# Decode's expert lists spread by TensorE products, and decode's probabilities in a zeroed layout 32 columns wide

### What does this kernel compute?

```python
o_a = nsa_attention(q_a, gate_a, nsa_full, win_ctx, q_pos0, win_pos0, cmp_pe, cmp_w, bias_a)
o_b = moba_attention(q_b, moba_full, q_pos0, bias_b)      # each ends in p @ v
y_a = jnp.einsum('btn,nd->btd', o_a, w_branch_a)
y_b = jnp.einsum('btn,nd->btd', o_b, w_branch_b)
mix = jnp.einsum('btd,de->bte', g_merge[:, :, 0] * y_a + g_merge[:, :, 1] * y_b, w_out)
h = layer_norm(DN_ALPHA * x + mix, ln1_g, ln1_b)
f = peer_ffn(h.reshape(B * T, D_MODEL), peer_wq, peer_keys, peer_u, peer_v)
y = layer_norm(DN_ALPHA * h + f, ln2_g, ln2_b)

# peer_ffn: 8 heads, 16 experts of 16,384 for each token and head, D_MODEL = 1024
fs, fpos = lax.top_k(cand, PEER_TOPK)
eidx = jnp.take_along_axis(cidx, fpos, axis=-1)
g = jax.nn.softmax(fs, axis=-1)
act = jax.nn.gelu(jnp.einsum('nd,nhkd->nhk', xb, u_tab[eidx]), approximate=False)
return jnp.einsum('nhk,nhkd->nd', g * act, v_tab[eidx])
```

### What was edited?

It does four things. The 64-row lists of the samples are spread on DVE to a matrix of 64 by 128 (one block for each sample, zero elsewhere) and multiplied with a head mask, which gives the 128 by 8 layout in PSUM; two DVE copies bring them to `eidx_s` and `gk_s`. The hidden rows are repeated by a product with a 0/1 matrix and two ScalarE copies. The three DRAM tensors and their DMAs go; the scores' round trip `s_scr` stays.

Decode's probabilities are kept as [page, sample, 32] with a sample's 8 rows at place 8 x (b mod 4) and zeros elsewhere, so four samples accumulate in the 32 partitions of one PSUM strip. The zeros are written by GpSimd memsets (5,376 columns), in place of two DVE memsets of PSUM. DVE masks and TensorE's `add_own` adds once for four samples. The MoBA probabilities are transposed by a product with a permutation matrix of 64 columns.

`big[:, 12288:16384]` now holds probabilities, so the second half of the output weights, which goes there, is loaded after the last value product.

```diff
-            sp.wait_ge(win_mm, 1)
-            load_out(1)
-
             sp.wait_ge(od_mm, NB)
             load_out(0)
+            load_out(1)
...
-            sp.wait_ge(h_sb, 3)
-            sp.dma_start(h_scr, x_n[0:NB, 2, :]).then_inc(hs_out, 16)
-            sp.wait_ge(hs_out, 16)
-            sp.dma_start(h_rep, h_scr.unsqueeze(1).broadcast_to([NB, TOPK, D])).then_inc(hrep_in, 16)
...
-            sp.wait_ge(nm_sb, FOUND_S)
-            sp.dma_start(g_scr.rearrange("b (h k) -> (b h) k", h=NH), gk[0:ROWS_S, 2, 0:TOPK]).then_inc(gs_out, 16)
-            sp.dma_start(e_scr.rearrange("b (h k) -> (b h) k", h=NH), eidx[0:ROWS_S, 2, 0:TOPK]).then_inc(es_out, 16)
-            sp.wait_ge(gs_out, 16)
-            sp.wait_ge(es_out, 16)
-            with nc.allow_non_contiguous_dma(reason="a small re-layout"):
-                for h in range(NH):
-                    sp.dma_start(gk_s[:, h:h + 1], g_scr.rearrange("n (h k) -> n k h", h=NH)[:, :, h:h + 1]).then_inc(gks_in, 16)
-                    sp.dma_start(eidx_s[:, h:h + 1], e_scr.rearrange("n (h k) -> n k h", h=NH)[:, :, h:h + 1]).then_inc(eis_in, 16)
...
             for b in range(NB):
                 load_values(pool, (1, 3), b)
+                if b == 1:
+
+                    pool.memset(big[:, 2626:3906], 0.0).then_inc(padz_sb, 1)
+                    pool.wait_ge(win_mm, 1)
+                    pool.memset(big[:, 12288:16384], 0.0).then_inc(padz_sb, 1)
...
-                    pool.wait_ge(eis_in, 16 * NH)
+                    pool.wait_ge(lists_sb, 1)
                     fetch_turn(SAMPLE_TURN, 2, eidx_s[:, :])
...
-            heads(0, ITEM_HEADS, 7)
+            for q in range(GROUPS):
+                head_group(0, 6, q)
+                if q == 1:
+                    act.wait_ge(hrep_mm, 1)
+                    for c in range(2):
+                        nc.scalar.copy(h_rep[:, c * 512:(c + 1) * 512], ps[:, 2 + c, :]).then_inc(hrep_sb, 1)
...
             for g in range(NPG):
-                last = tp(ps[:, 7 * (g // 4), (g % 4) * P:(g % 4 + 1) * P], pm[:, g * P:(g + 1) * P], ident)
+                last = mm(ps[:, 7, g * ROWS:(g + 1) * ROWS], pm[:, g * P:(g + 1) * P], cst[:, C_PERM:C_PERM + ROWS], start=True, stop=True)
...
+            def add_own(half):
+
+                pe.wait_ge(od_sb, half + 1)
+                mm(ps[0:4 * NB, 2, 0:P], cst[:, C_ZJ + 16 - 16 * half:C_ZJ + 48 - 16 * half], sel_n[:, half, :], start=half == 0, stop=half == 1)
+                mm(ps[0:NB, 3, :], cst[:, C_ZE + 4 - 4 * half:C_ZE + 12 - 4 * half], sel_m[:, half, :], start=half == 0, stop=half == 1).then_inc(oc_mm, 1)
+                if half == 0:
...
             for b in range(NB):
-                rb = slice(b * 8, (b + 1) * 8)
-                moba, nsa = 4 + 2 * (b % 2), 5 + 2 * (b % 2)
-                strip = [slice(k * STRIP, k * STRIP + 8) for k in range(STRIPS)]
-                if b < 2:
-
-                    pe.wait_ge(strips_zero, b + 1)
-                else:
-
-                    pe.wait_ge(od_sb, b - 1)
+                half, i = divmod(b, 4)
+                moba, nsa = 4 + 2 * half, 5 + 2 * half
+                strip = [slice(k * STRIP, (k + 1) * STRIP) for k in range(STRIPS)]
...
-                        mm(ps[strip[k], moba, :], pTm[:, g, rb], held[:, g, 0:512], start=first == 0, stop=first > 0, tile_position=(0, k * STRIP))
+                        mm(ps[strip[k], moba, :], pTm[:, g, b, :], held[:, g, 0:512], start=i == 0 and first == 0, stop=i == 3 and first > 0,
+                           tile_position=(0, k * STRIP))
...
-                if b:
-                    add_own(b - 1)
+                if b == 5:
+                    add_own(0)
                 for i in MRG_BEHIND[b]:
                     merge_gate(i)
-            add_own(NB - 1)
-
-            pe.wait_ge(od_sb, NB)
+            add_own(1)
...
+            def sample_lists():
+
+                pe.wait_ge(sel_sb, 1)
+                pe.wait_ge(hrep_sb, 2)
+                for i in range(2):
+                    last = mm(ps[:, 2, i * NH:(i + 1) * NH], spread[:, i, :], cst[0:ROWS_S, C_HM:C_HM + NH], start=True, stop=True)
+                last.then_inc(lists_mm, 1)
...
+            pe.wait_ge(sc0_sb, 16)
+            pe.wait_ge(sc_sb, 32)
+            for c in range(2):
+                last = mm(ps[:, 2 + c, :], cst[0:NB, C_MM:C_MM + 512:4], x_n[0:NB, 2, c * 512:(c + 1) * 512], start=True, stop=True)
+            last.then_inc(hrep_mm, 1)
             with pe.Fori(ITEM_HEADS, 7) as h:
...
                     add_rows(1, h, q)
+                    if h == 1 and q == 0:
+                        sample_lists()
...
-            v.memset(ps[:, 4:6, :], 0.0).then_inc(strips_zero, 1)
+            def into_strips(to, of):
+
+                for i in range(4):
+                    own.loose(v.tensor_copy(to.rearrange("p (a i r) -> p a i r", i=4, r=STRIP)[:, :, i, i * 8:(i + 1) * 8],
+                                            of.rearrange("p (a i r) -> p a i r", i=4, r=8)[:, :, i, :]))
+
+            dve.wait_ge(padz_sb, 2)
             dve.wait_ge(pmt_mm, 1)
-            for half in range(2):
-                to = pTm[:, 4 * half:4 * half + 4, :].rearrange("p g (b j r) -> p g b j r", b=NB, j=NPAIR)
-                of = ps[:, 7 * half, :].rearrange("p (g j b r) -> p g j b r", g=4, j=NPAIR, r=2)
-                for j in range(NPAIR):
-                    own.loose(v.tensor_copy(to[:, :, :, j, :], of[:, :, j, 0:NB, :]))
+            into_strips(big[:, 12288:14336], ps[:, 7, :])
...
+            def own_columns(half):
+
+                dve.wait_ge(od_mm, 4 * (half + 1))
+                own.loose(TT(sel_n[:, half, :], ps[:, 5 + 2 * half, 0:P], cst[:, C_MN:C_MN + P], ALU.mult))
+                own.loose(TT(sel_m[:, half, :], ps[:, 4 + 2 * half, :], cst[:, C_MM:C_MM + 512], ALU.mult))
+                own.settle()
+                v.engine_nop().then_inc(od_sb, 1)
...
+            for i, of in enumerate((of_sample.ea[0:ROWS_S], gk[0:ROWS_S, 2, 0:TOPK])):
+                own.loose(TT(spread[:, i, :].rearrange("p (n k) -> p n k", n=NB), of.unsqueeze(1).broadcast_to([ROWS_S, NB, TOPK]),
+                             cst[0:ROWS_S, C_SELB:C_SELB + NB].unsqueeze(2).broadcast_to([ROWS_S, NB, TOPK]), ALU.mult))
+            own.settle()
+            v.engine_nop().then_inc(sel_sb, 1)
...
-            steady(1, 1)
-
-            dve.wait_ge(hrep_in, 16)
+            def sample_lists():
+
+                dve.wait_ge(lists_mm, 1)
+                v.tensor_copy(eidx_s[:, :], ps[:, 2, 0:NH]).then_inc(lists_sb, 1)
+                v.tensor_copy(gk_s[:, :], ps[:, 2, NH:2 * NH]).then_inc(lists_sb, 1)
+
+            steady(1, 1, {4: [(sample_lists,)]})
+
+            dve.wait_ge(hrep_sb, 2)
```

More of the change, by code:

```diff
@@ L105 @@
 C_ZJ = C_JS
-C_ZE = C_ZJ + 60
-C_M24 = C_ZE + 15
+C_ZE = C_ZJ + 48
+C_PERM = C_ZE + 12
+C_M24 = C_PERM + ROWS
 C_B24 = C_M24 + 8
@@ L236, in hybrid_layer @@
         pc = big[0:ROWS, 2563:2626]
[L237 to L240, removed]
+        pTm = big[:, 12288:14336].rearrange("p (g b r) -> p g b r", b=NB, r=STRIP)
+        pTs = big[:, 14336:16384].rearrange("p (g b r) -> p g b r", b=NB, r=STRIP)
+        pTw = big[:, 2626:3650].rearrange("p (g b r) -> p g b r", b=NB, r=STRIP)
+        pTc = big[0:NCMP_D, 3650:3906].rearrange("p (b r) -> p b r", r=STRIP)
         sel_m = big[:, 3970:4994].rearrange("p (r c) -> p r c", r=2)
@@ L305, in hybrid_layer @@
         of_prompt, of_sample = Scratch(kv_flat, 2576), Scratch(ring_flat, 0)
+        spread = ring_flat[0:ROWS_S, 1024:1280].rearrange("p (i m) -> p i m", i=2)
         gsum = sb("gsum", [P, 2])
@@ L318, in hybrid_layer @@
         uv_rows = big[:, :].rearrange("p (s c) -> p s c", s=SLOTS)
-        h_scr = nc.dram_tensor("h_scr", (NB, D), F32).ap()
-        g_scr = nc.dram_tensor("g_scr", (NB, P), F32).ap()
-        e_scr = nc.dram_tensor("e_scr", (NB, P), U32).ap()
         s_scr = nc.dram_tensor("s_scr", (NB, NH * 256), F32).ap()
@@ L348, in hybrid_layer @@
         vp_used = [sem(f"vp_used{q}") for q in range(4)]
-        strips_zero = sem("strips_zero")
+        padz_sb = sem("padz_sb")
         qbd_sb, ez_sb, sd_mm = (sem(n) for n in ("qbd_sb", "ez_sb", "sd_mm"))
@@ L357, in hybrid_layer @@
         keys_in, q_sb, sc_mm, sc_sb = (sem(n) for n in ("keys_in", "q_sb", "sc_mm", "sc_sb"))
-        fsub_sb, gexp_sb, e_sb, hs_out, gs_out, es_out, hrep_in, gks_in, eis_in = (
-            sem(n) for n in ("fsub_sb", "gexp_sb", "e_sb", "hs_out", "gs_out", "es_out", "hrep_in", "gks_in", "eis_in"))
+        fsub_sb, gexp_sb, e_sb, hrep_mm, hrep_sb, sel_sb, lists_mm, lists_sb = (
+            sem(n) for n in ("fsub_sb", "gexp_sb", "e_sb", "hrep_mm", "hrep_sb", "sel_sb", "lists_mm", "lists_sb"))
         idx_st, idx_go = sem("idx_st"), sem("idx_go")
@@ L855, in _ @@
                 head_group(1, 1, q)
-            act.wait_ge(gks_in, 16 * NH)
+            act.wait_ge(lists_sb, 2)
             for q in range(TURN_G):
@@ L1136, in _ @@
```

(54 more changed lines are left out.)

### Where does the old version spend its time?

One profiled execution on the slowest core, in us unless ns is written; L12 is line 12 of the kernel. 1 busy time (PEld: TensorE's weight loads), 2 busy tenths in 40 slices (PEclk: granted clock), 3 DMA queues, 4 the chain that ended last, 5 costly groups with the idle time before them and its releaser, 6 DMA issues.

```text
span 1079.6 us, 14164 instructions
## 1 busy us (share of the span) xinstructions
PE 928.7 (86%) x4019; PEld 527.8 (49%) x4019; DVE 619.8 (57%) x1593; ACT 346.6 (32%) x1084; POOL 392.8 (36%) x429
## 2 busy tenths in 40 slices
PE   8999989999999998898998998778757777777775
PEld 6886666665677854455564643223221223322222
DVE  0002266661133879767665776888746677677664
ACT  2223244340001242642433433423312342332432
POOL 3320212222100245553443445445434445445440
PEclk9999999999999999999999999999999999999999
DMA  9984588989984799999999999999979999999994
GB/s 334 327 308 173 210 313 283 311 307 368 351 326 163 287 344 420 416 419 394 415 420 356 400 386 412 421 420 420 415 271 423 422 422 421 422 421 422 420 411 187
DMA packets 76094, 387.61 MB, mean 359 GB/s; under 512 B 11440, under 2 KB 14584, under 8 KB 41912
## 3 DMA queue, kind: packets, MB, share of 16 engines
q0 software_dynamic: 46320, 309.65, 71.2%
q1 hardware_dynamic: 25056, 71.34, 18.5%
q10 hardware_dynamic: 4656, 5.86, 1.5%
HBM read 383.74 MB, written 7.27 MB: 362 GB/s over the span
## 4 chain that ended last, share of the span: by engine, by line
PE 47%; DMA 29%; DVE 8%; issue 8%; ACT 4%; POOL 2%; POOLq 0%; SPq 0%; DVEq 0%; ACTq 0%
DMA big<-peer_uv,idx_r 26%; PE ps L1307 17%; PE ps L890 8%; PE ps L950 4%; PE ps L1198 3%; DVE big L1860 3%; DMA ring<-pack_kv 3%; PE ps L928 3%; POOL big L585 2%; PE ps L1162 2%; PE ps L1271 1%; PE ps L1137 1%; PE ps L1183 1%; ACT wts L784 1%; ACT kv_n L788 1%
## 5 line engine op out<-in xcount | busy, mean ns | idle before, releaser
L1307 PE MATMUL ps<-big,kv_n 128*128 128x512 f32 x1024 | 483.1, 617 | 115.3 <-ACT kv_n L788 115.0
L585 POOL DMA_INDIRECT big<-peer_uv,idx_r x264 | 312.8, 1185 | 356.5 <-PE ps L1307 270.3
L1860 DVE CUSTOM_DVE_ANT_0 big<-big,x_n 128x1024 f32<-128x1024 f32 x256 | 312.1, 1226 | 149.6 <-DMA big<-peer_uv,idx_r 145.9
L1307 PEld LDWEIGHTS ps<-big,kv_n 128*128 128x128 f32 x1024 | 190.2, 195 | 379.9 <-issue 197.1
L778 ACT ACTIVATE gel<-dots 128x2 f32<-128x2 f32 x132 | 26.9, 204 | 365.7 <-DVE dots L1860 365.7
L788 ACT ACTIVATE kv_n<-cst,wts 128x128 f32<-128x128 f32 (+1 forms) x264 | 90.8, 391 | 4.3
L890 PE MATMUL ps<-xT_r,ring 128*128 128x264 f32 x368 | 83.9, 392 | 5.1 <-DMA xT_r<-xT 5.1
L890 PEld LDWEIGHTS ps<-xT_r,ring 128*128 128x128 f32 x368 | 71.1, 194 | 17.5 <-DMA ring<-wall 5.0
L784 ACT ACTIVATE wts<-gk,gel 128x1 f32<-128x1 f32 (+1 forms) x256 | 61.4, 287 | 12.4 <-ACT gel L778 0.4
L1198 PEld LDWEIGHTS ps<-xT_r,ring 128*128 128x128 f32 x512 | 61.2, 191 | 7.4 <-issue 7.4
L1198 PE MATMUL ps<-xT_r,ring 128*128 128x128 f32 (+1 forms) x512 | 64.4, 280 | 0.0
(11 more groups left out here) (346 smaller groups left out, 909.3 us busy)
## 6 DMA issues: line engine op xcount, KB each, us to landing
ring<-wall SPq DMA_DIRECT2D x64, 512.0 KB, 6.6
ring<-pack_kv SPq DMA_DIRECT2D x52, 320.0 KB, 5.0
ring<-pack_kv POOLq DMA_DIRECT2D x44, 320.0 KB, 4.9
big<-pack_cmp POOLq DMA_DIRECT2D x42, 128.0 KB, 3.9
pg_r<-pack_kv SPq DMA_DIRECT2D x16, 320.0 KB, 6.2
pg_r<-pack_kv POOLq DMA_DIRECT2D x16, 320.0 KB, 6.2
big<-peer_uv,idx_r POOLq DMA_INDIRECT x264, 10.5
big<-wall SPq DMA_DIRECT2D x2, 2048.0 KB, 11.6
```

Source lines behind the costliest of these rows:

```text
L585: pool.indirect_dma_start(uv_rows[:, slot, :], None, a["peer_uv"], off).then_inc(uv_in[slot], 16)
L1307: return mm(ps[:, 4 + 2 * tt + c, :], at, row, start=False, stop=stop)
L1860: v.tensor_tensor_reduce(out=uv_rows[:, slot, 0:D], in0=uv_rows[:, slot, 0:D], in1=hrow, scale=1.0, scalar=0.0, op0=ALU.mult, op1=ALU.add, ...
```

### How fast was the old version?

| | |
|---|---|
| time, median of 3 (lowest, highest) | 1086.61 us (1085.20, 1089.31) |
| the profiled execution: time, span | 1081.24 us, 1079.6 us |
| TensorE matmul busy | 928.7 us, 86% |
| DVE busy | 619.8 us, 57% |
| ScalarE busy | 346.6 us, 32% |
| GpSimd busy | 392.8 us, 36% |
| DMA: bytes, mean rate | 387.61 MB, 359 GB/s |
| DMA indirect loads of expert rows (GpSimd's queue, with others) | 309.65 MB, 71.2% of 16 engines' span |
| granted TensorE clock, mean | 0.978 of full |

### What did the forecast say?

From mid-run on, indirect expert-row loads (DMA about 421 GB/s) set the pace; in decode's values, TensorE work counts. 1086.6 - 9 (lists' wait) - 6 (masked sums) + 1 (zeroing) = 1072.5; predicted 1072 us, 1066 to 1078.

### What happened to the run time?

The edit saved 1.5% of the run time.

The kernel after took 1070.03 us (median of 4, 1068.83 to 1070.78), the kernel before 1086.09 us beside it (4 runs, 1085.20 to 1089.31). The ratio is 0.9854, with a 95% interval of 0.9829 to 0.9878: 1.5% faster. The profiled execution took 1069.35 us, with a span of 1067.7 us. The profiled execution of before (1081.24 us) was among the shortest of its kernel, so the two traces are 11.9 us apart where the medians are 16.1 apart.

The account below looks back on a forecast made before the run.

Parts of the forecast that it names:

- slower case: Decode's values: zeroing slows DVE's softmax and copies and holds page loads by more than 15 us, giving 1093 us; slower 0.02.
- The lists' wait, -9 us: Where decode's lists come in: GpSimd's 13.1 us wait for DRAM vanishes, regaining 9.0 us of lost transfer.
- The masked sums, -8.5 counted as -6 us for late pages: Decode's values, 232 to 306 us: TensorE does the sums twice, not eight times, -8.5 us, counted as -6.
- hazard: Decode's values: DMA is almost full there too and pages may come late, so -6 us is counted, not -8.5.
- The zeroing, "it may show 1 us": Before decode's values: GpSimd zeroes 5,376 columns in 5.3 us from about 225, ending as DVE asks at 231; +1 us.
- The copies of the hidden rows fall where DMA has the queue full and cost nothing: Hidden rows' copies on ScalarE and PE, about 1 us each, fall where DMA's queue is full; no cost.
- The second half of the output weights, "later, but 20 us ahead of its use": Output weights' second half is loaded later, yet 20 us before use; no term in the sum.

### Why was the prediction right, and where its steps missed?

1072 us was forecast, within 1066 to 1078, and the kernel took 1070.0 us. The main cause was named: decode's expert lists no longer travel through DRAM. With that part alone (the hidden rows' trip gone too, which nets about 0.5 us) the kernel took 1074.9 us beside 1084.9, and in a second set 1078.9 beside 1087.3. GpSimd's wait of 13.1 us for the lists vanished, and DMA, which had moved 258, 4 and 244 GB/s in three stretches of 5 us, moved 415 to 426.

The prediction's sum, 1086.6 - 9 - 6 + 1, is 1072.6 and not 1072.5, and its slower case of 1093 us has no working. Luck had a part: two costs of about 5 us each that it had at nothing cancelled, as shown below. In the two traces the expert loads came 5.4 us earlier at their start, lost 1.0, won a net 0.5 around the hidden rows and 7.5 at the lists: 12.4 us, against 11.9 between the spans. The medians are 16.1 us apart; the rest has no step in these traces, and the trace of before was one of its kernel's short ones.

**The lists' wait, -9 us: right in kind, too large by a fifth.** The sum took DMA's idle time, 9.0 us, for the gain. Measured from one issue of an expert load to the same issue in the other trace, the expert loads gained 7.5 us at that turn, and 7.4 with the lists' part alone. The lead was 17 us at the first load behind the wait and shrank to 12.3 within four turns, where it had been 4.8 before; why it shrank was not settled. The likely reason for the wait is that sixteen small loads stood behind 8 KB row loads in full queues: they took SyncE from 763.7 to 797.2 us to issue, one of them alone 10.7 us, and DMA had run dry (4 GB/s at 795 to 800 us) before the last was out. With the index loads moved ahead of the weight loads, all issued by 785.95 us, GpSimd still waited 11.4 us and the kernel took 1085.4 us, no less than before. The packets under 512 B fell from 11,440 to 9,088 with the change. The Trainium skill, DMA: Bandwidth & Descriptors, "Rules for kernel authors", says that a last dimension that isn't contiguous is lowered to one descriptor for each element; the trace agrees, as 16 loads of 128 elements are 2,048 of the 2,352 packets that went.

**The masked sums, -8.5 counted as -6 us for late pages: right in kind, with a gross term that was too large and a hazard that came true.** The sum took the busy time of six of eight sums, and that did fall by 8.6 us. But one sample's sums hold TensorE for only 1.20 us, so six are worth 7.2. The stretch of decode's values went from 74.3 to 69.8 us, 4.5 less, with 2.0 us of waiting for pages; timed in one set, the whole change is 4.7 us (by ratios) to 7.8 us (by medians) under the lists' part alone. With six of the eight sums left out and all else as before, the stretch took 67.2 us with no page wait, and the kernel 1080.2 us beside 1084.9. The stretch lost 7.1 us there, so the work is worth its 7.2 us where no page is late. The new layout, made alone, gave 0.4 us (within 3): its trace had 3.9 us of page waits while DMA was full, and a granted clock of 0.66 in the 5 us behind them. Why the waits are longer there than in the three traces of the whole change (2.0, 2.4 and, with the hidden rows' product moved one head later, 2.8 us) stays open. So does their cause. TensorE comes to the sixth sample's pages sooner, 13.4 us after it began on the fourth's where it was 15.5 before; but with six sums left out it was 13.1 us, and no page was late. The pages were slower, though: in 255 to 290 us SyncE's page loads took a median of 10.5 us to land with the change, 8.7 with six sums left out, 6.0 before. What slowed them was not tried.

**The zeroing, "it may show 1 us": right in size, by another path.** The prediction had it cost 5.3 us (its own rows give 5.2) and end just as DVE asks for it. The two memsets took 4.7 us and ended at 227.8 us, 2 us before DVE's copies needed it. What showed is what the prediction had only in its slower case, the slowing of DVE's softmax: one DVE instruction took 1.96 us instead of 0.24, and ended with the memset. From the transposes of the prompt's attention output to the merge gate behind decode's softmax (209.09 to 232.23 us before, 207.31 to 231.28 after) it took 0.8 us more.

**"The copies of the hidden rows fall where DMA has the queue full and cost nothing": wrong.** This is where an expected gain went. Taken through DRAM, the hidden rows cost 5.3 us: so much earlier, against the kernel before, came the expert loads behind that place, and 6.2 us in the four other traces without the trip. For 15 us DMA was full by its share (0.99 to 1.04) and moved 299, 263 and 349 GB/s, and TensorE ran short of rows. Here are these windows of the kernel before:

```profile
570.00:575.00 5.00, 5.00 (x24) 3.21 (x23) 2.70 (x9) 1.94 (x7) 2.77 (x4) 1.00 1.04 299
575.00:580.00 5.00, 3.54 (x23) 2.53 (x21) 0.57 (x2) 0.00 (x0) 1.89 (x2) 1.00 1.02 263
580.00:585.00 5.00, 2.27 (x3) 1.17 (x4) 3.31 (x9) 1.83 (x8) 0.00 (x0) 0.72 0.99 349
```

The product in its place gave 4.8 of the 5.3 us back, and 5.7 of 6.2 in the three other traces that have it there. Alone it takes 2.1 us, not "about 1 us". It stood right behind another product of 8 rows; the granted clock went from 1.00 to 0.50 (2.4 to 1.2 GHz) within it, the 14 matmuls behind it took 634 ns each on average in place of 430 or so, GpSimd waited 9.7 us for a slot, and DMA fell to 146 GB/s. With the product moved one head later the clock stayed at 1.00 in both places, and only 0.3 us were lost there; the kernel took 1067.9 us where the whole change took 1071.2, a difference hardly clear of noise by itself. The prediction saw neither the cost of the old way nor that of the new; the two nearly cancel, which is why the sum still came out.

**The second half of the output weights, "later, but 20 us ahead of its use": right.** TensorE's output products took 14.02 us in both traces.

### What carries over to other kernels?

Where DMA sets the pace, a small trip through DRAM is priced by the queue that it joins: look for the wait at its far end and for the rate of the stretch, and build the data on an engine with room. Issuing such a trip a little earlier may not help, since the time passes in the queue (18 us here).

A gain of TensorE in a stretch where DMA is also full has to be counted against the loads, and taken from the chain rather than from busy time. Its size then varies with how the loads fall. Follow one event that repeats, such as the issue of the nth load, in both traces: its steps show what was won and given back, where the totals cancel.

### What did the runs show of the hardware that had not been expected?

The granted clock fell to 0.50 while TensorE had no gap: 5.00 of 5.00 us busy at 630 to 635, 635 to 640 and 640 to 645 us. Ahead of the fall it did 1.88 us of products of 8 rows by 8 columns and began on products of 8 rows. The same fall showed in all four traces with the two side by side, at about 636, 644, 645 and 636 us, and in none at that place with them apart. The Trainium skill, TensorE: Matmul & The Clock Gate, "Part 1: The HAM clock gate", ties the clock to how busy TensorE has been recently; by the busy time of the profile it should not have fallen here, and the measurement decides.

DMA can be full by its share and yet slow: 1.02 with 263 GB/s while the 0.5 MB of repeated hidden rows was loaded, against 1.02 with 421 for expert rows alone.

The start of decode's values varied by some 8 us between traces (231.28 to 238.99 us), also between kernels with the same code ahead of it, where loads of pages paced the work. Timed runs of one kernel were spread from 1081 to 1094 us. A gain of 5 us in such a kernel needs many runs, or the steps inside one trace.
